# Hybrid attention layer: keys rotated two tiles at a time, latent keys rotated once and doubled by ScalarE, zeros by ScalarE, two tie steps as one

**Profiler page.** How to read it: one execution, slowest core, us unless ns; L and a number is a source line. 1 busy time by engine, 2 the same in 40 slices (tenths; PEclk the granted TensorE clock), 3 DMA queues, 4 the chain that set the end, 5 groups by cost and what they waited for, 6 DMA issues and landing times. The chain is left out here.

```text
span 215.1 us, 3375 instructions; the slowest of 8 cores (211.3 to 215.1 us)
## 1 busy us (share of the span) xinstructions
PE 195.2 (91%) x1122; PEld 170.1 (79%) x1122; DVE 167.1 (78%) x382; ACT 135.3 (63%) x282; POOL 117.8 (55%) x138
## 2 busy tenths in 40 slices
PE   0499999999689999989999999999999999999960
PEld 0498999999468988958877888888899898888740
DVE  3588999684089999999999999629998797758252
ACT  2579999166387684626554424949586989954241
POOL 2224440539745987999999958431752402952011
PEclk9999999999999999999999999999999999999997
DMA  4999996914940385595760760000563110620002
GB/s 55 279 276 319 289 254 176 221 65 73 161 160 0 80 183 133 126 222 196 201 158 10 194 189 2 5 0 0 113 181 99 49 49 0 106 93 3 2 0 99
DMA packets 13682, 25.92 MB, mean 121 GB/s; under 512 B 2272, under 2 KB 3552, under 8 KB 13664
## 3 DMA queue, kind: packets, MB, share of 16 engines
q1 hardware_dynamic: 13664, 25.70, 45.6%
HBM read 25.17 MB, written 0.52 MB: 119 GB/s over the span
## 5 line engine op out<-in xcount | busy, mean ns | idle before, releaser
L438 POOL TENSOR_TENSOR wlo<-wraw,whi 128x512 fp32r<-128x512 f32 x56 | 73.3, 1337 | 33.4 <-ACT whi L565 31.4
L843 PE MATMUL psum<-whi,uhi 128*128 128x512 f32 (+1 forms) x128 | 50.4, 394 | 0.7 <-POOL wlo L438 0.7
L844 PE MATMUL psum<-wlo,uhi 128*128 128x512 f32 (+1 forms) x128 | 49.0, 383 | 0.0
L845 PE MATMUL psum<-whi,ulo 128*128 128x512 f32 (+1 forms) x128 | 49.0, 383 | 0.0
L565 ACT ACTIVATE whi<-wraw 128x512 fp32r<-128x512 f32 (+1 forms) x62 | 36.2, 621 | 15.2 <-DMA wraw<-wrest 15.2
L1316 DVE TENSOR_SCALAR_CACHE_REDUCE hits<-score,cand 128x1024 uint8<-128x1024 f32 x31 | 39.4, 1270 | 0.0
L843 PEld LDWEIGHTS psum<-whi,uhi 128*128 128x128 f32 x128 | 24.2, 189 | 5.9 <-POOL wlo L438 2.4
L845 PEld LDWEIGHTS psum<-whi,ulo 128*128 128x128 f32 x128 | 24.2, 189 | 4.1
L844 PEld LDWEIGHTS psum<-wlo,uhi 128*128 128x128 f32 x128 | 24.3, 190 | 3.5
L480 POOL TENSOR_TENSOR flo<-fraw,fhi 128x516 fp32r<-128x516 f32 x8 | 10.7, 1338 | 19.8 <-ACT fhi L602 19.8
L1158 DVE TENSOR_TENSOR plo<-psum,phi 128x512 fp32r<-128x512 f32 x16 | 10.8, 689 | 5.1 <-PE psum L845 3.4
(11 more groups left out here) (236 smaller groups left out, 461.6 us busy)
## 6 DMA issues: line engine op xcount, KB each, us to landing
wraw<-wrest SPq DMA_DIRECT2D x56, 256.0 KB, 4.0
xraw<-xt SPq DMA_DIRECT2D x7, 512.0 KB, 7.8
fraw<-wfirst SPq DMA_DIRECT2D x8, 258.0 KB, 6.0
wraw<-wkeys SPq DMA_DIRECT2D x6, 224.0 KB, 5.6
xraw<-xt SPq DMA_DIRECT2D x2, 256.0 KB, 5.5
caus<-caus SPq DMA_DIRECT2D x1, 512.0 KB, 7.7
h<-xrows SPq DMA_DIRECT2D x1, 512.0 KB, 6.0
fgain<-fgain SPq DMA_DIRECT2D x1, 512.0 KB, 7.3
```

What stands on the lines that cost most here:

```text
L438: g.tensor_tensor(split_of(c, 1)[:, k, 0:CHUNK_W[c]], raw, hi, ALU.subtract).then_inc(s_wlo, 1)
L843: te.matmul(dst, xh, wh, start=first, stop=False, **kw)
L844: te.matmul(dst, xh, wl, start=False, stop=False, **kw)
L845: return te.matmul(dst, xl, wh, start=False, stop=last, **kw)
```

**Timings so far.**

| | before |
|---|---|
| device time, median of 2 runs | 215.36 us (215.34 to 215.37) |
| the profiled execution | 216.89 us, slowest core's span 215.1 us |
| PE busy | 195.2 us (91%) |
| DVE busy | 167.1 us (78%) |
| ACT busy | 135.3 us (63%) |
| POOL busy | 117.8 us (55%) |
| the last two tie steps (lines 1368, 1370) | 0.73 us at 157.62, 1.79 us at 159.60 |
| the two zero fills (line 524) | 0.95 us each, from 112.34 |
| transpose of the rotated query (qraw) | starts at 115.75, 0.5 us of waiting for POOL before it |

**Reference program.**

```python
def reference(x, positions, norm_in_gain, w_in, kv_norm_gain, w_uk, w_uv, idx_k_norm_gain,
              branch_norm_gain_a, branch_norm_gain_b, w_out, final_norm_gain):
...
        u = rmsnorm(h, norm_in_gain[layer])
        proj = u @ w_in[layer]
        qa, ka, va, za, qb, ckv, zb, iq, ik, iw = split_columns(proj)

        qa = apply_rope(qa.reshape(B, S, N_HEADS_A, HEAD_DIM), cos_h, sin_h)
        ka = apply_rope(ka.reshape(B, S, N_HEADS_A, HEAD_DIM), cos_h, sin_h)
...
        o_a = dilated_mixture(qa, ka, va).reshape(B, S, WIDTH_A)
        y_a = rmsnorm(o_a * jax.nn.silu(za), branch_norm_gain_a[layer])
...
        ckv = rmsnorm(ckv, kv_norm_gain[layer])
        kb = apply_rope(ckv @ w_uk[layer], cos, sin)
...
        o_lat = indexed_sparse_attention(qb, kb, ckv, iq, ik, iw)   # top 256 causal keys by index score
...
        h = h + jnp.concatenate([y_a, y_b], axis=-1) @ w_out[layer]
    return rmsnorm(h, final_norm_gain)
```

**Change tried.** GpSimd rotates the keys two tiles at a time; the first pair is rotated in the middle of the ZB lows, no longer ahead of them. It rotates one copy of the latent keys, and ScalarE copies the rotated 16 columns into the other half, on which TensorE's transpose now waits. ScalarE, no longer GpSimd, zero-fills qahi and qalo, and it adds -1e30 to the causal row. The last two tie steps become one operation with that row.

```diff
--- before.py
+++ after.py
@@ -140,7 +140,7 @@
 
 
 DUTY_AT = {9: [("clo",)], 20: [("kbT", 0), ("kbT", 1)], 26: [("qa",)]}
-TIE_STEPS = 7
+TIE_STEPS = 6
 
 
 def hybrid_layer(nc, xt, xrows, wfirst, wkeys, wrest, cols, pos, bits, strip_in, caus_in, g_kv_in, g_ik_in,
@@ -317,6 +317,7 @@
         s_tr, s_hi, s_fa, s_fv = sem("transposed"), sem("rounded_part"), sem("freed_by_act"), sem("freed_by_dve")
         s_chi, s_clo, s_pad, s_padv = sem("ckv_rounded"), sem("ckv_split"), sem("q_padded"), sem("v_padded")
         s_keylow = sem("keys_split")
+        s_kb2, s_causm = sem("kb_doubled"), sem("causal_shifted")
         s_sc, s_mk, s_ex, s_pv = sem("scores"), sem("masked"), sem("exps"), sem("values")
         s_on, s_ol, s_uvd, s_ob = sem("a_gated"), sem("latent_out"), sem("uv_done"), sem("b_gated")
         s_yss, s_ym, s_yr = sem("y_squares"), sem("y_means"), sem("y_rstd")
@@ -467,12 +468,16 @@
                 rope(v.rearrange("p (h d) -> p h d", d=HD), c, s, shape, ropeA[:, 0:HA, :], ropeB[:, 0:HA, :],
                      done, count)
 
-            def rope_key(t):
-                pool.wait_ge(s_pev, UNIT_AT["K", t])
+            def rope_two_keys(t):
+                pool.wait_ge(s_pev, UNIT_AT["K", t + 1])
                 if t == 0:
                     pool.wait_ge(s_sin, 4)
                     pool.wait_ge(s_ka0, 1)
-                rope_heads(ka[:, t, :], t, s_rk, t + 1)
+                shape = [P, 2, HA, ROT]
+                c, s = (x[:, t:t + 2].rearrange("p t a b -> p t (a b)").unsqueeze(2).to_broadcast(shape)
+                        for x in (cosd, sind))
+                a, b = (x[:, :, :].rearrange("p (t h) d -> p t h d", h=HA) for x in (ropeA, ropeB))
+                rope(ka[:, t:t + 2, :].rearrange("p t (h d) -> p t h d", d=HD), c, s, shape, a, b, s_rk, t // 2 + 1)
 
 
             for k in range(KT):
@@ -497,31 +502,21 @@
             rstd(rs_i[:, 0:T], ms_i[:, 0:T]).then_inc(s_ri, 1)
             pool.wait_ge(s_ikr, 1)
             lows(C_ZA)
-            rope_key(0)
             pool.wait_ge(s_csq, T)
             g.tensor_scalar(ms_i[:, T:2 * T], ms_i[:, T:2 * T], 1.0 / LAT, EPS, ALU.mult, ALU.add).then_inc(s_mi, 1)
             pool.wait_ge(s_mi, 2)
             rstd(rs_i[:, T:2 * T], ms_i[:, T:2 * T]).then_inc(s_ri, 1)
-            rope_key(1)
-            lows(C_ZB)
-            rope_key(2)
-            rope_key(3)
-
+            lows(C_ZB, 0, 4)
+            rope_two_keys(0)
+            lows(C_ZB, 4)
+            rope_two_keys(2)
             lows(C_V)
 
             pool.wait_ge(s_fa, freed(USE_AT[("kb", 1)])[0])
-            shape = [P, T, 2, ROT]
-            tables = [x[:, 0:T].rearrange("p t a b -> p t (a b)").unsqueeze(2).to_broadcast(shape)
-                      for x in (cosd, sind)]
-            rope(kb[:, :, :, :], *tables, shape, *(x[:, :, :].rearrange("p (t e) d -> p t e d", e=2)
-                                                   for x in (ropeA, ropeB)), s_rkb, 1)
+            rope(kb[:, :, 0, :], *(x[:, 0:T].rearrange("p t a b -> p t (a b)") for x in (cosd, sind)), [P, T, ROT],
+                 ropeA[:, 0:T, :], ropeB[:, 0:T, :], s_rkb, 1)
             lows(C_QA)
-            rope_key(4)
-            rope_key(5)
-
-            pool.wait_ge(s_tr, USE_AT[("kbT", 1)] + 1)
-            for q in (qahi, qalo):
-                g.memset(q[:, :, :, :].bitcast(F32), 0.0).then_inc(s_pad, 1)
+            rope_two_keys(4)
 
             def rope_query(name, count):
                 pool.wait_ge(s_pev, UNIT_AT[name, 0])
@@ -691,9 +686,15 @@
             evac("V", 0)
             highs(C_QA, 4)
             evac("V", 1)
+            act.wait_ge(s_rkb, 1)
+            a.activation(kb[:, :, 1, 0:ROT], kb[:, :, 0, 0:ROT], ACT.Copy).then_inc(s_kb2, 1)
             act.wait_ge(s_clo, 1)
             for n in range(2):
                 part_high(("kbT", n), *natural(kbhi, ("kbT", n), n))
+            for q in (qahi, qalo):
+                a.activation(q[:, :, :, :].rearrange("p n e q -> p (n e) q"),
+                             ident[:, :].unsqueeze(1).to_broadcast([P, HA, P]), ACT.Copy, scale=0.0).then_inc(s_pad, 1)
+            a.activation(caus[:, :], caus[:, :], ACT.Copy, bias=-BIG).then_inc(s_causm, 1)
             evac("QA", 0)
             highs(C_QB, 0, 4)
             evac("V", 2)
@@ -934,7 +935,7 @@
                 te.matmul(dst, q, iklo[:, cols], start=False, stop=True).then_inc(s_isc, 1)
 
             def key_turn(p):
-                pe.wait_ge(s_rk, TA)
+                pe.wait_ge(s_rk, TA // 2)
                 pairs = [ka[:, t, p * P:(p + 1) * P] for t in range(TA)]
                 turn(("K", p, 0), pairs[0:4])
                 turn(("K", p, 1), pairs[4:TA])
@@ -977,7 +978,7 @@
             unit("K", 5)
             unit("V", 0)
             unit("V", 1)
-            pe.wait_ge(s_rkb, 1)
+            pe.wait_ge(s_kb2, 1)
             for n in range(2):
                 turn(("kbT", n), [doubled(kb[:, 4 * n + j]) for j in range(4)])
             unit("QA", 0)
@@ -1364,10 +1365,9 @@
                     step(v.scalar_tensor_tensor(eq[:, :], rank[:, :], need[:, 0:1], eq[:, :], ALU.is_le, ALU.mult))
                 elif n == 4:
                     step(v.scalar_tensor_tensor(s, s, candf, eq[:, :], ALU.is_gt, ALU.add))
-                elif n == 5:
-                    step(v.tensor_scalar(s, s, BIG, -BIG, ALU.mult, ALU.add))
                 else:
-                    step(v.tensor_tensor(s, s, caus[:, :], ALU.min))
+                    dve.wait_ge(s_causm, 1)
+                    step(v.scalar_tensor_tensor(s, s, BIG, caus[:, :], ALU.mult, ALU.add))
 
             def mask(i):
                 dve.wait_ge(s_sc, i + 1)
```

**Estimate beforehand.** TensorE was taken to bound the kernel from about 41 us to 205 us; +2.9 us of wait less 0.5 and 0.3 us of vanished waits gave +2.1 us, so 217.5 us, range 215.2 to 219.0 us.

**After the run.** The kernel now needs 1.2% more time.

The new kernel took 218.50 us (median of 11 runs), the kernel before 215.36 us (median of 10 in the same comparison). The ratio of the new kernel to the one before is 1.0123, with a 95% interval of 1.0089 to 1.0157: slower by some 2.6 us, 1.2%. The medians hold every execution, also the slow ones (up to 238.22 us) in which cores of a die show a lower clock; the ratios leave those out.

What follows compares the result with a forecast made beforehand.

Steps and rivals of the forecast that it cites:

- The wait would be 2.9 us: Ahead of TensorE's latent-key transpose: ScalarE's copy ends near 105.9 us, so TensorE idles about 2.9 us.
- 0.8 us of small waits would vanish in unit QA and ahead of the rotated query: TensorE's waits inside unit QA vanish, 0.5 us back; the wait for the rotated query at 115.75 us gives 0.3 us.
- The sum of +2.1 us: On TensorE's path: +2.9 us of wait, -0.5 us in unit QA, -0.3 us at the rotated query, together +2.1 us.
- The other savings would be off the path: Paired key rotations and zeros save GpSimd about 4.6 us, but its next work waits for ScalarE or transfers.
- The fused tie step: Near 160 us it saves VectorE 1 us at most, where TensorE doesn't wait for it.
- The zeros and the causal row would fit in ScalarE's idle time: Some 3.5 us of ScalarE work fits between the kbT rounding and the later QA evacuation.

**Why the prediction was right, and where its parts were off.**

The prediction was slower by 1.0%, to 217.5 us; measured were 218.50 us and a ratio of 1.0123. It had the path and the main wait right; that the size came out so close is in part luck, as two of its terms erred in opposite directions. The main cause is the one that it named: TensorE has to wait for ScalarE's copy of the rotated latent-key columns, and that copy stands in ScalarE's program behind a stretch that waits for weight transfers. TensorE idled 2.1 to 3.0 us on the eight cores where it had idled nothing. With the copy moved ahead of ScalarE's last four roundings of QA weights, and nothing else changed, the kernel took 213.41 us, 0.9934 of the kernel before; with the single rotation and the late copy as the only change to the kernel before it took 1.0171 of it.

- *The wait would be 2.9 us.* The traces show 2.08 to 3.04 us, half of the cores under 2.35 us. The place was right, the size high for most cores; on the slowest it was 3.04 us. It was worked out from one core of the kernel before, on which ScalarE began the evacuation of V1 2.7 us after TensorE began to transpose the latent keys; over the eight cores that distance was 2.1 to 3.5 us. In the new kernel, counted from the end of TensorE's last matmul of V1, it was 1.3 to 2.3 us.
- *0.8 us of small waits would vanish in unit QA and ahead of the rotated query.* Right: from the transpose of the latent keys (kb) to that of the query the cores whose clock stayed took 12.0 to 12.1 us, where the kernel before took 12.8 to 12.9 us. The wait ahead of the query was 0.3 us, as the prediction had it, and not the 0.5 us of the table before: there the starts lie 0.50 us apart (115.25 and 115.75), of which the matmul takes 0.23.
- *The sum of +2.1 us.* This step missed a term, the clock. From TensorE's transpose of the latents (proji) to that of the rotated query, the cores whose clock stayed took 39.7 to 40.0 us against 38.2 to 38.3 us before, only +1.5 to 1.7 us. On five of eight cores the granted clock fell from 2.4 to 1.2 GHz around the end of the wait, and they took 41.3 to 42.2 us, +3.0 to 3.9 us. The slowest core was one of them. The prediction took an idle TensorE to cost its idle time alone; on those five cores the open wait also cost 1.4 to 1.6 us behind it. Over the eight cores the stretch grew by 2.7 us in the mean, and 0.3 us came back at the end (below): a wait sized too long and a clock left out nearly cancelled, by luck.
- *The Trainium skill, "TensorE: Matmul & The Clock Gate", section "What's actually happening"*, describes a monitor that halves the array's pulses, 1.2 GHz for 2.4 GHz, when the array has recently been idle. The trace agrees: behind the idle stretch the starts of 512-column matmuls lay 0.42 to 0.43 us apart, and 0.23 us once the granted clock was back at 1.00. The experiment agrees too: with nine matmuls that nobody needs put inside the wait the clock stayed at 1.00 from 98 to 108 us on all cores in both profiled executions, and the kernel took 1.0082 and 1.0051 of the kernel before, where the unfilled one took 1.0123 and 1.0100.
- *The other savings would be off the path.* Nearly. With the latent keys' rotation put back on GpSimd and all the rest of the change kept, the kernel took 213.98 us, 0.9972 of the kernel before: the paired rotations, the moved zeros and the fused tie step are worth about 0.3% together. In that kernel the stretch from kb to the rotated query took 12.4 to 12.6 us, 0.3 to 0.4 us less than before, and from there to the end it took 0.4 us less.
- *The fused tie step (two of VectorE's steps of settling ties made into one) would not be seen.* It took 1.25 us where the two steps had taken 0.73 and 1.79 us, so it saved VectorE 1.27 us, more than the 1 us named. On core 1 TensorE needed 49.60 us before and 49.53 us after from the query's transpose to the sixth head's value product, which spans that step: 0.07 us came of it.
- *The zeros and the causal row would fit in ScalarE's idle time.* Right: they took 1.05, 1.06 and 1.05 us, and 3.01 us of waiting for TensorE still stood behind them.

From the query's transpose to the end the new kernel took 0.3 us less by the medians of the cores (99.0 against 99.3 us). Up to the end of TensorE's last matmul both took 92.2 us, so the 0.3 us lie behind it. With the latent keys' part as the only change the end took 99.2 us, so most of it comes with the rest of the change; which part of that gives it stays open.

**What to carry to other kernels.**

When work is handed to an idle engine, look at where that engine stands in its own program at the moment of need, not at how busy it is: ScalarE was busy 64% of the new kernel's span, yet a copy of 0.30 us arrived 2 to 3 us late, because it was put behind loads that had nothing to do with it. Place such a copy right behind the event that makes its input ready: here that one move turned a loss of 1.2% into a gain of 0.7%. And price an open wait of TensorE with what the clock may cost behind it: here waits of 2.1 to 3.0 us were followed by a loss of 1.4 to 1.6 us on the cores where it fell.

**What the runs showed of the hardware.**

The clock fell behind waits of much the same length on some cores and not on others. Over the three profiled executions with an open wait (the new kernel twice, and the kernel before with the single rotation and the late copy alone) it fell on 15 of 24 cores. The mean granted clock from 98 to 108 us was 0.83 on 14 of them, 0.67 on one, and 1.00 on the other nine. Waits that brought it down ran from 2.11 to 3.08 us, waits that didn't from 2.08 to 3.18 us, so within this range the length of the wait doesn't decide it. Nor did the fall come at a fixed time: it came 1.9 to 4.4 us after the wait began, on seven of the 15 cores while the wait was still open and on eight after it. What decides it, these numbers leave open. The same page of the Trainium skill, "TensorE: Matmul & The Clock Gate", in the section "What's actually happening", says of the start of a kernel that the monitor runs free of it, so that the number of slow matmuls differs from run to run; no run here tests that for a wait in mid-kernel, but the scatter between the cores would fit it. With nine matmuls put into the wait, which left 0.92 us of idle time or less, the clock fell on none of 16 cores.
